# Recurrence projections: the mix of values in two parts, and another place for the last bonus

## What was changed

The mix is cut in a head (two thirds) and a tail (one third). For the values the head is made before the product of the unit key, and the tail stays behind the tables. The last pair's bonus is written to the place of the shifted activations instead of its slot, and the wait for its store moves from the end of the projections to the end of the first pair's chunks.

```diff
--- before.py
+++ after.py
@@ -1838,6 +1838,7 @@
         w_mm, w_out, a_mm, a_out, sq_out, norm_mm, rooted, inverse, spread_mm, kk_out, scanned, exps, widened, products = (
             sem(f"rp_{n}") for n in ("w_mm", "w_out", "a_mm", "a_out", "sq", "norm_mm", "rooted", "inverse", "spread", "kk",
                                      "scanned", "exps", "widened", "products"))
+        bonus_at = lambda p: bonus if p < 3 else R["old"]
         bonus_mm, bonus_ok, chain, first_high = (
             sem(f"rp_{n}") for n in ("bonus_mm", "bonus_ok", "chain", "first_high"))
         h_hi, h_lo = S["h_parts"]
@@ -1869,10 +1870,10 @@
                     for n in range(4 + 3 * p, min(7 + 3 * p, 14)):
                         load_block(sp, S, n, rwkv_block(A, n))
                     sp.wait_ge(bonus_ok, p + 1)
-                    sp.dma_start(O["bonus_scratch"][p], bonus).then_inc(R["spilled"], 16)
+                    sp.dma_start(O["bonus_scratch"][p], bonus_at(p)).then_inc(R["spilled"], 16)
                     if p < 3:
                         sp.dma_start(pair_out[p], home[:, 0:PAIR_COLS]).then_inc(R["spilled"], 16)
-                sp.wait_ge(R["spilled"], 16 * 7)
+                sp.wait_ge(R["spilled"], 16 * 6)
 
             @block.gpsimd
             def _(pool):
@@ -2009,19 +2010,25 @@
                     ins.then_inc(chain, 1)
                     dve.wait_ge(chain, count[0])
 
-                def mix(n, dst):
+                def mix_head(n, dst):
                     dve.wait_ge(head_old, n + 1)
                     rwkv_mixed(nc, R, dst, out_of(n), n, slice(0, 2)).then_inc(head_mix, 1)
+
+                def mix_tail(n, dst):
                     dve.wait_ge(tail_old, n + 1)
                     rwkv_mixed(nc, R, dst, out_of(n), n, slice(2, 3)).then_inc(tail_mix, 1)
                     dve.wait_ge(head_mix, n + 1)
                     dve.wait_ge(tail_mix, n + 1)
 
+                def mix(n, dst):
+                    mix_head(n, dst)
+                    mix_tail(n, dst)
+
                 def bonus_of(p):
                     dve.wait_ge(bonus_mm, p + 1)
                     if p:
                         dve.wait_ge(R["spilled"], 32 * p)
-                    nc.vector.tensor_tensor(thirds(bonus), pA[:, :, 0:PIECE], thirds(v), ALU.mult).then_inc(bonus_ok, 1)
+                    nc.vector.tensor_tensor(thirds(bonus_at(p)), pA[:, :, 0:PIECE], thirds(v), ALU.mult).then_inc(bonus_ok, 1)
 
                 nc.vector.tensor_scalar(R["ka1"][:, :], par[:, PAR["ka"]:PAR["ka"] + 4], -1.0, 1.0, ALU.mult, ALU.add)
                 nc.vector.tensor_scalar(R["rest"][:, :], par[:, PAR["mu"]:PAR["mu"] + 14], -1.0, 1.0, ALU.mult, ALU.add)
@@ -2076,12 +2083,13 @@
                     dve.wait_ge(widened, p + 1)
                     link(nc.vector.tensor_tensor(k, k, wide, ALU.mult))
                     nc.vector.scalar_tensor_tensor(r, r, col("rk"), k, ALU.mult, ALU.mult).then_inc(products, 1)
+                    mix_head(n + 2, v)
                     link(nc.vector.tensor_tensor(a, kk, a, ALU.mult))
                     dve.wait_ge(exps, 2 * p + 2)
                     for w, x in ((0, a), (1, k)):
                         nc.vector.tensor_tensor(BK[:, 0:16, w, :], prompt(x), prompt(grow), ALU.mult)
                         link(nc.vector.tensor_tensor(BK[:, 16, w, 0:32], x[:, SEQ:T], grow[:, SEQ:T], ALU.mult))
-                    mix(n + 2, v)
+                    mix_tail(n + 2, v)
                 bonus_of(3)
                 dve.wait_ge(bonus_ok, 4)
 
@@ -2149,6 +2157,8 @@
                 sp.wait_ge(out_done, 32)
                 if loads:
                     sp.wait_ge(R["pair_in"], R["pair_count"])
+                if first_pair:
+                    sp.wait_ge(R["spilled"], 16 * 7)
 
             @block.tensor
             def _(pe):
```

## What the kernel has to compute

```python
def _rwkv_mix(p, shift_prev, wkv_prev, lp):
    prev = jnp.concatenate([shift_prev[:, None].astype(p.dtype), p[:, :-1]], axis=1)
    xm = p + (prev - p) * lp['rwkv_mu']
    r, k, v, wd, ad, gd = jnp.split(xm, cuts, axis=-1)
    w_raw = -jax.nn.softplus(-(lp['rwkv_w0'] + jnp.tanh(wd) @ lp['rwkv_w2'])) - 0.5
    a = jax.nn.sigmoid(lp['rwkv_a0'] + ad @ lp['rwkv_a2'])
    ...
    kk = (k * lp['rwkv_kk'].reshape(RWKV_HEADS, HEAD_DIM)).astype(jnp.float32)
    kk = kk / jnp.maximum(jnp.sqrt(jnp.sum(kk * kk, -1, keepdims=True)), 1e-12)
    k = k * (1 + (a - 1) * lp['rwkv_ka'].reshape(RWKV_HEADS, HEAD_DIM))
    ...
    bonus = jnp.sum(r * k * lp['rwkv_rk'], -1, keepdims=True) * v
    y = (y + bonus.reshape(b, t, RWKV_DIM)) * g
```

## Baseline

| quantity | value |
|---|---|
| time, median of 3 runs | 2591.53 us (2590.05 to 2594.55) |
| the profiled execution's own time | 2589.22 us |
| its span | 2587.5 us |
| TensorE busy | 2389.3 us (92%) |
| VectorE busy | 1138.9 us (44%) |
| ScalarE busy | 736.2 us (28%) |
| GpSimd busy | 514.6 us (20%) |
| 815 to 1036 us, the projections: TensorE busy | 205.40 of 221.00 us, mean granted clock 0.98 |
| store of a bonus, issue to landing, median | 2.7 us |

### One profiled run, no edit

How to read it: one execution, slowest core, us unless ns; L and a number is a source line. 1 busy time by engine, 2 the same in 40 slices (tenths; PEclk the granted TensorE clock), 3 DMA queues, 4 the chain that set the end, 5 groups by cost and what they waited for, 6 DMA issues and landing times. The chain is left out here.

```text
span 2587.5 us, 47554 instructions
## 1 busy us (share of the span) xinstructions
PE 2389.3 (92%) x19959; PEld 2086.7 (81%) x19959; DVE 1138.9 (44%) x2279; ACT 736.2 (28%) x1401; POOL 514.6 (20%) x377
## 2 busy tenths in 40 slices
PE   6998998999857998988998999999999999989998
PEld 3777884454536888888887999977999999989998
DVE  5542225555524344555555212266333323345665
ACT  4332125565513343212223110122111111123332
POOL 4001210000021131000003133341332332323332
PEclk8997998999968999988998999999999999999999
DMA  7435422101254231111103111142111111131221
GB/s 285 146 122 161 131 66 111 34 1 49 75 159 146 69 101 69 63 51 51 49 3 102 37 49 46 45 135 92 52 41 50 49 41 50 47 86 45 79 79 46
DMA packets 160710, 201.58 MB, mean 78 GB/s; under 512 B 14921, under 2 KB 144266, under 8 KB 156850
## 3 DMA queue, kind: packets, MB, share of 16 engines
q1 hardware_dynamic: 154866, 182.81, 21.6%
q0 software_dynamic: 5632, 15.74, 2.1%
HBM read 170.68 MB, written 31.99 MB: 78 GB/s over the span
## 5 line engine op out<-in xcount | busy, mean ns | idle before, releaser
L165 POOL CAST w_hi<-w_raw 128x1024 fp32r<-128x1024 f32 (+1 forms) x115 | 117.6, 1023 | 1347.6 <-DMA w_raw<-in_w_in 474.0
L173 PE MATMUL pP_u<-h_hi,w_hi 128*128 128x352 f32 x1056 | 340.9, 323 | 0.3 <-PEq L2919 0.3
L174 PE MATMUL pP_u<-h_lo,w_hi 128*128 128x352 f32 x1056 | 338.5, 321 | 0.0
L175 PE MATMUL pP_u<-h_hi,w_lo 128*128 128x352 f32 x1056 | 338.2, 320 | 0.0
L167 POOL TENSOR_TENSOR w_lo<-w_raw,w_hi 128x1024 fp32r<-128x1024 f32 (+1 forms) x115 | 272.8, 2372 | 9.2
L173 PEld LDWEIGHTS pP_u<-h_hi,w_hi 128*128 128x128 f32 x1056 | 198.1, 188 | 0.7 <-issue 0.6
L174 PEld LDWEIGHTS pP_u<-h_lo,w_hi 128*128 128x128 f32 x1056 | 198.4, 188 | 0.0
L175 PEld LDWEIGHTS pP_u<-h_hi,w_lo 128*128 128x128 f32 x1056 | 197.9, 187 | 0.0
L3207 DVE TENSOR_TENSOR conv<-conv,conv_sig 128x1056 f32<-128x1056 f32 x22 | 50.2, 2282 | 312.5 <-ACT conv_sig L3175 312.5
L173 PE MATMUL pP_d<-a_piece_hi,w_hi 128*128 128x352 f32 x528 | 173.5, 329 | 10.5 <-DVE a_piece_lo L3365 8.4
L3374 DVE TENSOR_TENSOR a_piece_lo<-aT,a_piece_hi 128x1408 fp32r<-128x1408 f32 (+1 forms) x71 | 135.8, 1917 | 93.2 <-ACT a_piece_hi L3303 93.2
(11 more groups left out here) (512 smaller groups left out, 5043.6 us busy)
## 6 DMA issues: line engine op xcount, KB each, us to landing
w_raw<-in_w_up SPq DMA_DIRECT2D x44, 512.0 KB, 4.0
ybT<-in_w_ada SPq DMA_DIRECT2D x9, 2048.0 KB, 7.8
w_raw<-in_w_in SPq DMA_DIRECT2D x30, 512.0 KB, 4.2
kv_ring<-in_pool_kv SPq DMA_DIRECT2D x80, 128.0 KB, 2.2
w_raw<-in_w_down SPq DMA_DIRECT2D x20, 512.0 KB, 3.4
pair_scratch<-hT SPq DMA_DIRECT2D x3, 2752.0 KB, 9.8
cx<-in_pool_c POOLq DMA_DIRECT2D x64, 128.0 KB, 3.0
cx<-in_pool_c SPq DMA_DIRECT2D x64, 128.0 KB, 2.8
```

Source lines behind the costliest of these rows:

```text
L165: engine.tensor_copy(hi, source).then_inc(done, 1)
L173: nc.tensor.matmul(out, w_hi, x_hi, start=start, stop=False)
L174: nc.tensor.matmul(out, w_hi, x_lo, start=False, stop=False)
L175: return nc.tensor.matmul(out, w_lo, x_hi, start=False, stop=stop)
```

## A guess before measuring

The prediction took TensorE to set the pace where the change acts. It summed 9.9 us (waits), 1.7 us (slow stretch) and 2.0 us (stage's end) to 13.6 us saved, giving 2578 us, range 2573 to 2584 us.

## Timing with the edit

Run time went down by 0.7%.

The changed kernel took 2572.94 us (median of 6 runs, 2571.67 to 2574.66) against 2592.22 us for the kernel before on the same chip (6 runs). The ratio is 0.993 with a 95% interval of 0.992 to 0.994: 19.3 us less, or 15.6 to 20.7 us by the interval. The profiled execution took 2571.67 us, 17.5 us less than that of before (2589.22 us).

A forecast was written before the change was run, and what follows sets the result against it.

The forecast's parts named there:

- The three waits: Among the projections, TensorE's three waits of about 3.3 us for VectorE's mix of values should go: minus 9.9 us.
- The slack behind it: First pair: the first two thirds of the mix end near 878.4 us, about 1.5 us before TensorE is free.
- The slow stretch: After the first wait TensorE ran 4 us at a granted clock of 0.57; its going saves 1.7 us, counted once.
- The stage's end: From bonus store to next stage's first load: the end moves up at most 2.4 us, less the barrier's hiding: 2.0 us.
- VectorE's work "the same in sum": In the projections, VectorE's total work was claimed to stay the same after the mix is moved.
- the last third of the mix ending "about where it did": In the projections, the mix's last third ends about as before and is needed only two thirds of a block later.
- The way to slower: Without pauses the granted clock falls over 221 us from 0.98 to 0.90, adding 18 us: 2596 us; slower chance 0.03.

## Looking back

### Why the prediction was right, and which of its terms were too small

The main cause of the gain is that TensorE no longer waits for the mix of values: by the traces the three pairs in which it waited are 13.8 us shorter in all, of 17.5 us between the two profiled executions. With the two-part mix alone the kernel took 2576.68 us, 14.4 us less than the kernel before in the same set of runs (2591.1 us), and its trace has the same 44.90 us for a pair of heads as the full change, against 48.4 to 50.1 us before. With the first part put back by one unit-key product and one table (about 2.7 us of VectorE), waits of 1.1 us came back in all three pairs. With the whole mix, uncut, ahead of the unit key's product the pairs took 44.90 us too. So the release of TensorE depends on when the first two thirds of the mix end, and that is what was moved.

- **The three waits, 9.9 us.** Right: three waits of 3.3 us are gone. The slack behind it also held: the prediction had the first two thirds of the mix end about 1.5 us before TensorE is free, and moving them 2.7 us later gave waits of 1.1 us, so the slack was 1.6 us.
- **The slow stretch, 1.7 us, counted once.** It is some 4 us behind a wait with TensorE at about half its clock. Right in kind, too small in number. The prediction read the granted clock behind two of the three waits (0.57 and 1.00), counted one slow stretch, and did not look behind the third, where it was 0.61. The second pair, which had no slow stretch, lost 48.43 - 44.90 = 3.53 us to its wait; the first and third lost 5.09 and 5.15 us. The two stretches were worth 1.56 + 1.62 = 3.2 us.
- **A term left out: the restart.** The second pair's 3.53 us is 0.24 us more than its listed wait of 3.29 us. In the trace matmuls of 0.32 us start every 0.16 us, so that each runs beside the end of the one before. The listed wait begins at the end of the last one, so 0.16 us of that overlap is lost besides; and the second matmul behind the wait starts 0.24 us after the first, 0.08 us later than usual. Three times 0.24 us is 0.7 us. TensorE's timeline in the kernel before, second pair:

```profile
929.68 0.32 PE L175 MATMUL pB_e<-h_hi_rw,w_lo 128*128 128x352 f32 x1
933.28 0.40 PE L173 MATMUL pB_e<-h_hi_rw,w_hi 128*128 128x352 f32 x1 [3.29 <-DVE hT L1806]
933.52 0.32 PE L174 MATMUL pB_e<-h_lo_rw,w_hi 128*128 128x352 f32 x1
933.68 0.32 PE L175 MATMUL pB_e<-h_hi_rw,w_lo 128*128 128x352 f32 x1
```

- **The stage's end, 2.0 us.** The gap between TensorE's last bonus product and its first chunk matmul fell from 8.23 to 5.88 us, by 2.35 us, near the bound of 2.4 us that the prediction gave before it took 0.4 us off for the barrier; the barrier hid next to nothing of the store's landing. With the bonus's new place alone the gap is the same 5.88 us, while the time (2590.78 us) cannot be told from that of before.
- **VectorE's work "the same in sum", and the last third of the mix ending "about where it did".** Both missed. VectorE's busy time rose from 1138.9 to 1145.4 us, nearly all of it in the small table products (4.0 to 10.6 us), six of which, in place of three, now take over 1 us beside GpSimd's splitting of weights. In the first pair the two of them took 1.03 and 2.38 us in place of 0.18 and 1.02, and the last third ended 13.7 us behind the start of the first matmul after the product that makes `a`, in place of 11.6 us. It cost nothing: no wait of TensorE shows it.
- **The way to slower.** The forecast alternative was that without pauses the granted clock would fall over the whole stage, from 0.98 to 0.90. It did not: it was 1.00 from 815 to 1013 us, the projections up to their last matmul block.

The sum by the traces is 13.8 + 2.35 = 16.1 us against 13.6 us forecast. The measured 19.3 us (15.6 to 20.7) is more than either, and the time, 2572.94 us, came out at the very low edge of the range of 2573 to 2584 us, 0.06 us below it. The 3.2 us between 16.1 and 19.3 us are not located; the two traces show 1.4 us of it away from the two places of the change. How much code that is the same varies can be seen from the six traces of this study. The first matmul behind the product that makes `a`, in the first pair, starts between 870.5 and 875.2 us, with nothing changed ahead of it; from the first chunk matmul to the end of the span it is 1550.4 to 1553.7 us. Whether the two parts gain more together than apart is not shown either: alone their medians were 14.4 and 0.3 us below the kernel before, with intervals of 10.1 to 18.7 us less, and of 3.9 us less to 1.0 us more.

### What to carry to other kernels

When one engine waits for a buffer that another frees, look at which part of the freeing work releases it and put that part first; the rest can stay where its own inputs arrive. Here the last third stayed; with it moved too, VectorE waited 2.7 us for it in every pair and the stage ended 2.9 us later. Price a pause of TensorE by the spacing of the same matmul in successive rounds, not by the listed wait: here 9.9 us of waits cost 13.8 us. Where a stage ends on the landing of a small store, give its source a place that the next stage does not reuse and wait for it there: here that took 2.35 us off the gap between the stages, too little to show in the time of the whole kernel by itself.

### What the runs showed of the hardware

Behind a pause of 3.3 us of TensorE its granted clock fell in some rounds and not in others, in the same order in two kernels that kept the waits (the kernel before, and the one with the bonus's place alone): in both the granted clock was 0.57, 1.00 and 0.61 in the 4 us behind the first, second and third wait. 0.57 is near the lower level of 1.2 GHz, with matmuls 0.29 us apart in place of 0.16. By the spacing of the matmuls, the fall shows not at the restart but a little after it, about 0.4 us in the first case and 0.9 us in the third. TensorE's timeline in the kernel before, behind the restart at 883.30 us:

```profile
883.53 0.41 PE L174 MATMUL pB_e<-h_lo_rw,w_hi 128*128 128x352 f32 x1
883.74 0.49 PE L175 MATMUL pB_e<-h_hi_rw,w_lo 128*128 128x352 f32 x1
884.03 0.49 PE L173 MATMUL pB_e<-h_hi_rw,w_hi 128*128 128x352 f32 x1
```

Three pauses of 1.1 us, with the first part of the mix put back by one product and one table, left the clock at 1.00. In the kernel before, from 887.3 to 895.0 us, with TensorE busy throughout, it was 1.00 again. By the Trainium skill, page "TensorE: Matmul & The Clock Gate", section "What's actually happening", the throttled state is the default and activity releases it; the return to 1.00 agrees with that. Why the second pause did no harm stays open.

VectorE's product of 128x32 elements takes 0.18 us when GpSimd is idle and took up to 2.38 us in the changed kernel. The timelines of VectorE and of GpSimd there, first pair:

```profile
882.05 2.38 DVE L2091 TENSOR_TENSOR hT<-rw_slots 128x32 f32<-128x32 f32 x1
```

```profile
880.91 3.48 POOL L167 TENSOR_TENSOR w_lo<-w_raw,w_hi 128x1024 fp32r<-128x1024 f32 x1
```

It ended at 884.43 us, just behind GpSimd's instruction (884.39 us), and in the last pair, where GpSimd has nothing left to do in this stage, it took 0.18 us. The Trainium skill, page "SBUF — State Buffer", section "Who interferes with whom", says that a VectorE instruction with two SBUF inputs contends with a GpSimd instruction that reads SBUF; the trace agrees.
